# The order of TensorE's work in a step of layer 1's attention: whole-array work, scores on row halves, values on column halves

### What is the reference?

```python
def mla_attention(q_nope, q_rope, k_nope, k_rope, v):
    ...
    def block(args):
        qn, qr, bi = args
        qpos = bi * Q_BLOCK + jnp.arange(Q_BLOCK)
        s = (jnp.einsum('bqhd,bkhd->bhqk', qn, k_nope)
             + jnp.einsum('bqhr,bkr->bhqk', qr, k_rope)).astype(jnp.float32) * scale
        s = jnp.where(chunk_mask(qpos, kpos), s, -jnp.inf)
        p = jax.nn.softmax(s, axis=-1)
        return jnp.einsum('bhqk,bkhd->bqhd', p.astype(v.dtype), v)
```

### What does the change do?

pe_sum loses its first part, which becomes pe_over. In TensorE's program the second group's turn, the two output products of the last unit and pe_over move ahead of pe_scores. In VectorE's program dve_project moves ahead of dve_top. ScalarE's, POOL's and SP's programs stay as they are, and no instruction is added or removed.

```diff
-    def pe_sum(self, e, u, ada):
-        nc, n = self.nc, self.block(u) + 1
+    def pe_over(self, e, u, ada):
+
         if u:
             e.wait_ge(self.mixed, u)
         if u in self.ada_at:
             ada.pe(e, self.ada_at.index(u))
         e.wait_ge(self.inverse, u + 1)
-        nc.tensor.transpose(self.t.ps[:, 6, P:2 * P], self.over[u % 2], self.t.ident[:])
+        self.nc.tensor.transpose(self.t.ps[:, 6, P:2 * P], self.over[u % 2], self.t.ident[:])
+
+    def pe_sum(self, e, u):
+        nc, n = self.nc, self.block(u) + 1
         v = self.values(u // NB)
...
                 if self.U - 4 <= cur < self.U - 1:
                     self.pe_out(e, 0, 0, (range(0, 3), range(3, 6), range(6, NB))[cur - self.U + 4])
+                if len(self.groups(cur)) > 1:
+                    self.pe_turn(e, cur, 1)
+                if cur == self.U - 1:
+                    self.pe_out(e, 0, 1)
+                    self.pe_out(e, 1, 0)
+                self.pe_over(e, cur, ada)
             if far is not None:
                 self.pe_scores(e, far)
...
             if cur is not None:
-                if len(self.groups(cur)) > 1:
-                    self.pe_turn(e, cur, 1)
-                if cur == self.U - 1:
-                    self.pe_out(e, 0, 1)
-                    self.pe_out(e, 1, 0)
-                self.pe_sum(e, cur, ada)
+                self.pe_sum(e, cur)
...
+            if cur is not None and f is not None:
+                self.dve_project(e, f, 7)
             if far is not None:
                 self.dve_top(e, far)
             if cur is not None:
-                if f is not None:
-                    self.dve_project(e, f, 7)
                 if i == 6 and c + 2 < NB:
                     self.dve_weights(e, c + 2)
```

### Where does the old version spend its time?

The page is one execution under the profiler, slowest core; times in us unless marked ns, Lnnn a source line. Parts: engine busy times, 40 slices in busy tenths (PEclk is TensorE's granted clock), DMA queues, the critical chain, the costliest instruction groups (busy, mean ns, idle before and its releaser), DMA issues. The chain is left out here.

```text
span 2485.9 us, 35610 instructions
## 1 busy us (share of the span) xinstructions
PE 2315.6 (93%) x13223; PEld 1794.3 (72%) x13223; DVE 1709.7 (69%) x3279; ACT 1348.4 (54%) x2173; POOL 658.0 (26%) x577
## 2 busy tenths in 40 slices
PE   7999998899998999899998989989983999999998
PEld 6587886555556987677776878767762888888886
DVE  4799995678763226666766365247756888888886
ACT  5546212455554375556565342455553887777874
POOL 2446220011100002667778300002314122112210
PEclk9899998899999999999999989989995999999999
DMA  4121314011003232223333331211126999999995
GB/s 154 28 83 62 87 39 144 18 52 52 26 26 130 79 77 71 79 74 89 88 107 96 127 137 37 103 51 35 52 78 261 391 381 384 398 388 383 384 396 182
DMA packets 163541, 362.38 MB, mean 146 GB/s; under 512 B 34976, under 2 KB 82800, under 8 KB 163372
## 3 DMA queue, kind: packets, MB, share of 16 engines
q1 hardware_dynamic: 149964, 313.80, 34.9%
q0 software_dynamic: 13104, 46.17, 6.8%
q10 hardware_dynamic: 304, 0.15, 0.0%
HBM read 326.47 MB, written 38.86 MB: 147 GB/s over the span
## 5 line engine op out<-in xcount | busy, mean ns | idle before, releaser
L1035 ACT ACTIVATE a_pT<-ps 128x512 f32<-128x512 f32 (+3 forms) x176 | 79.8, 484 | 169.3 <-PE ps L913 168.0
L3819 POOL DMA_INDIRECT out_dram<-m_q,e_token x15 | 34.0, 2267 | 446.0 <-DVE m_q L4017 446.0
L1047 ACT ACTIVATE a_p<-ps,a_stat 128x384 f32<-128x384 f32 (+7 forms) x192 | 129.0, 673 | 19.9 <-DVE a_stat L1126 13.6
L2804 ACT ACTIVATE l_lat<-ps,h_stat 128x384 f32<-128x384 f32 (+7 forms) x128 | 94.2, 741 | 78.4 <-DVE h_stat L2994 40.2
L960 PE MATMUL ps<-l_wo,a_mixT 128*128 128x512 f32 x256 | 119.7, 594 | 0.9 <-DVE a_y L2182 0.9
L2384 POOL TENSOR_TENSOR ada_acc<-ada_acc,ada_w 128x384 f32<-128x384 f32 x112 | 117.1, 1046 | 8.8
L3648 DVE TENSOR_TENSOR x_w2l<-x_raw,x_w2h 128x4096 fp32r<-128x4096 f32 x23 | 101.8, 4425 | 17.9 <-ACT x_w2h L3640 17.9
L2814 ACT ACTIVATE h_pT<-ps 128x512 f32<-128x512 f32 (+2 forms) x192 | 83.5, 490 | 56.1 <-PE ps L2687 56.1
L3648 DVE TENSOR_TENSOR x_w1l<-x_raw,x_w1h 128x4096 fp32r<-128x4096 f32 x23 | 101.8, 4425 | 16.0 <-ACT x_w1h L3640 16.0
L3640 ACT ACTIVATE x_w2h<-x_raw 128x4096 fp32r<-128x4096 f32 x24 | 87.2, 3633 | 42.0 <-PE ps L3856 36.1
L3648 DVE TENSOR_TENSOR x_w0l<-x_raw,x_w0h 128x4096 fp32r<-128x4096 f32 x23 | 101.8, 4425 | 8.3 <-ACT x_w0h L3640 8.0
(11 more groups left out here) (725 smaller groups left out, 7169.6 us busy)
## 6 DMA issues: line engine op xcount, KB each, us to landing
x_raw<-in_w_gate SPq DMA_DIRECT2D x25, 2048.0 KB, 11.3
x_raw<-in_w_down SPq DMA_DIRECT2D x24, 2048.0 KB, 10.9
x_raw<-in_w_up SPq DMA_DIRECT2D x23, 2048.0 KB, 12.0
ada_w<-in_w_ada POOLq DMA_DIRECT2D x64, 384.0 KB, 3.8
m_ufT<-in_w_up SPq DMA_DIRECT2D x9, 2048.0 KB, 12.0
m_ufT<-in_w_down SPq DMA_DIRECT2D x8, 2048.0 KB, 13.0
l_raw<-in_e_w_in SPq DMA_DIRECT2D x28, 512.0 KB, 3.8
m_ufT<-in_w_gate SPq DMA_DIRECT2D x7, 2048.0 KB, 10.2
```

The source lines that it names most:

```text
L1047: nc.scalar.activation(self.p[2 * (u % 2) + side][:, 0:pair.width], self.S(u, side)[:, 0:pair.width], ACT.Exp, bias=self.stat[:, 1, s], sc ...
L2804: self.nc.scalar.activation(p[:, 0:w].rearrange("p (i n) -> p i n", i=2) if w > 512 else p[:, 0:w], self.S(u, side), ACT.Exp, bias=self.st ...
```

### How fast was the old version?

| | |
|---|---|
| median of three runs | 2484.03 us |
| profiled execution: span, first to last instruction | 2485.9 us |
| profiled execution: time outside that span | none is given on the page |
| TensorE busy over the span | 2315.6 us (93%) |
| VectorE, ScalarE, POOL busy | 1709.7, 1348.4, 658.0 us |
| mean granted clock of TensorE | 0.965 of full speed |

### What happened to the run time?

The edit cost 0.83% of the run time.

The changed kernel takes 2507.11 us at the median (2497.28 to 2512.45, four runs), against 2484.0 for the kernel before: a ratio of 1.0083, interval 1.0065 to 1.0100. Beside many runs of the kernel before it gave 2502.82 (2502.12 to 2511.85, five runs), 1.0088, interval 1.0072 to 1.0105. So it is slower by 18 to 23 us. The profiled execution took 2502.18 us, its span is 2500.4. The forecast was 2502.3, slower, in a range of 2489 to 2522.

What follows compares the result with a forecast made beforehand. TensorE bounds layer 1's attention loop (busy 351.1 of 377.3 us). Eight pairs give 18.4, the first pair -1.55, modulation products +1.4: 18.3 us more than the median 2484.03, so 2502.3, range 2489 to 2522.

Steps and rivals of the forecast that it cites:

- The two waits: Waits for dve_out and act_move move ahead of TensorE's scores; gross cost over the loop 24.0 us.
- Over behind dve_out: From scores of block 2 to block 3, pe_over's wait now delays the scores: 4.5 us, a loss of 1.55.
- The second turn behind act_move: From scores of block 7 to block 0, scores wait for ScalarE's moves after the exponentials: 7.9 us, loss 1.65.
- the signs: Profile after: loop idle up some 20 us or more, new waits, projection waits gone, score starts 47 us per pair.
- The gain in the wide steps: Projection waits (7.3 us) go; from scores of block 4 to block 5, 0.46 and 0.1 for the switch saved.
- The switch price: One TensorE array shape change saved per step, 0.1 us (bounds 0 and 0.2), at most 6.2 over 62 steps.
- A: At the start of the scores, dve_out and moves mostly done, only gains stand: faster, 2470.5 us, chance 0.07.
- C: The two big waits come to half and the rows-to-columns switch is free: no change, 2484.1 us, chance 0.10.
- B: Long VectorE operations beside POOL and half clock in five pairs: 15 us more, 2518, chance 0.22.
- The step 3-4: From scores of block 3 to block 4: 0.3 us of the 1.55 lost just before comes back.
- The modulation products: Of 13 groups, two (units 22 and 31) stand in steps where they were covered: +1.4 us in the sum.
- The last pair: Last of eight head pairs, own block order but the same two waits: taken as equal, 2.3 us longer.

Runs made afterwards that it cites:

- e3: Changed kernel with pe_over put back behind the scores, the second turn still ahead of them: 2490.4 us, 1.0022 of the kernel before.
- e5: Changed kernel with dve_out ahead of VectorE's weight and rope splits in the last two steps of a pair: 2499.5 us, 1.0065 of the kernel before.
- the paddings: Changed kernel with eight idle transposes in one step of each of seven pairs, ahead of over (2500.6 us, 1.0063) or behind it (2509.2 us, 1.0093).
- e4: Changed kernel with the second turn put back behind the scores, over still ahead of them: 2490.5 us, 1.0020 of the kernel before.
- e2: Kernel before with only VectorE's edit, dve_project ahead of dve_top, TensorE's order as before: 2476.2 us, 0.9963 of the kernel before.
- e7: Kernel before with dve_project ahead of dve_top, and over moved behind the values, next to the following step's first turn: 2474.3 us, 0.9953.
- e8: e7 with dve_out also ahead of VectorE's weight and rope splits: 2482.7 us, 0.9996 of the kernel before.
- e6: Changed kernel with eight idle transposes ahead of over in one step of each of seven pairs: 2500.6 us, 1.0063 of the kernel before.

### Why was the prediction right, and where it was off?

**The two waits** were the cause. Over behind dve_out: forecast +1.55 at 2-3, measured +1.49 in that pair; e3 to e5 and the paddings show it. The second turn behind act_move: +1.65 forecast at 7-0, measured +1.56; e3 and e4 show it.

**Of the signs** named, the new waits came in the right gaps, the projection waits went, and the starts stand 46.5 us apart in that pair and 48.0 at the mean, for a forecast of 47. One sign missed: TensorE's idle time was to rise by some 20 us or more, and it rose by 15.5. What the new waits added replaced older ones: 7.3 us of the projection and 8.0 of the scores for the exponentials.

**The gain in the wide steps** came nearly as worked out: the projection waits are gone, and 4-5 is 5.47 for a forecast of 5.4. The 0.1 for the switch is not seen there, since in that pair e2 has 5.47 without it.

**The switch price** of 0.1, with bounds 0 and 0.2, holds: 0.20 us from scores to values, 0.15 saved at 0-1 against e3, and 0.14 to 0.16 in two gaps of e7. The rule of the Trainium skill (TensorEngine Tiling (Array Packing), Key Properties) that TensorE drains when the tiling mode changes agrees with these rows, the direct change from rows to columns included.

**The rivals.** The faster one (A, 2470.5) wanted no wait at the new places. They hold 23.5 and 11.4 us of waits, and e3 and e4 each give some half of the time back where one of them is undone. No change (C) wanted these waits at half their size and is out with them. B is taken up under the clock.

**Sizes that were off.** The step 3-4 was forecast at 5.65 and took 4.94 in that pair: I had carried the long copy and rope split of VectorE over from the trace of before, and they came shorter here (0.47 and 0.75 us instead of 1.07 and 1.55), beside other operations of POOL. Over six pairs this gap is 6.20 and 5.85 in the two profiled executions, with before's 6.26, so the forecast -0.3 lies between them. The modulation products: I put the group of unit 22 at the end of the pair, but it stands ahead of the scores of block 2 that begin it (the 1-2 gap before that is 4.40, without such a group 3.73). The last pair was forecast at 2.3 longer; up to its last scores it was 0.4 shorter (37.6 to 37.2), and 1.0 longer (38.5) in the second profiled execution. The kernel before has a long VectorE operation there; that its absence is the reason is argued. Against that, the inner pairs grew by 3.1 and not 2.3, partly through the clock (below). At 2-3 alone they grew by 2.2 and not 1.55, as most of them have no modulation products in that gap of the kernel before, and at 1-2 they became shorter by 0.55 where I had a loss of 0.2. The sum, 18.3, stands beside 19.3 that the loop has lost by its last over transpose (1370.5 to 1389.9). That it is so near is in part luck: errors of either sign in these terms cancel, and one term, the clock, is not in the sum at all.

**The clock.** Rival B had this mechanism at 15 us. Over the first seven pairs the clock was 1.00 in the kernel before and 0.97 in the changed one:

```profile
995.30:1310.20 314.90, 296.39 (x2740) 234.70 (x2740) 213.68 (x573) 186.76 (x454) 220.69 (x242) 1.00 0.31 86
```

```profile
995.80:1330.00 334.20, 300.71 (x2742) 240.69 (x2742) 212.49 (x576) 183.25 (x456) 221.44 (x243) 0.97 0.29 81
```

Of the 19.3 us that these pairs grew, 15.0 are idle time and 4.3 are busy time for the same work. The clock falls four times in them, each time right behind one of the new waits: three times behind the wait at over, or at the modulation products ahead of it, in the gap 2-3 (1.88, 1.88 and 2.24 us, in pairs 4, 5 and 6), once behind the second turn. The first seven pairs of e2 and e3, with over behind the scores, and of e7, with over behind the values, stay at 1.00; e8 has one fall. The same wait does not always bring it. Here is over in pair 5 of the two profiled executions of the changed kernel, with a score product behind it that takes 0.63 us in one and 0.40 in the other:

```profile
1236.38 0.35 PE L2698 MATMUL ps<-ident,l_lat 128*128 128x128 f32 x1 [1.88 <-DVE h_v L3015]
1238.11 0.63 PE L2672 MATMUL ps<-h_krTh,h_qrT 64*128 64x512 f32 x2
```

```profile
1234.09 0.33 PE L2698 MATMUL ps<-ident,l_lat 128*128 128x128 f32 x1 [1.88 <-DVE h_v L3015]
1235.14 0.40 PE L2672 MATMUL ps<-h_krTh,h_qrT 64*128 64x512 f32 x2
```

The gap 3-4 that begins there is 6.47 in the one and 5.39 in the other. The longest fall is at the 7-0 gap of pair 5, after the wait of 1.22 us:

```profile
1269.25 1.03 PE L2687 MATMUL ps<-ident,l_lat 128*128 128x128 f32 x6 [1.22 <-ACT h_pT L2818]
...
1272.38 3.25 PE L2709 MATMUL ps<-h_pT,l_qlT 128*64 128x128 f32 x28
```

```profile
1268.00:1280.00 12.00, 10.78 (x88) 9.60 (x89) 2.81 (x10) 6.41 (x16) 7.93 (x10) 0.72 0.12 34
```

The 28 value products take 3.25 us instead of 1.75, the mean granted clock of that stretch is 0.72, and the two gaps 7-0 and 0-1 are 8.58 and 7.82. At full clock the same two gaps of that pair are 8.44 and 4.91 (e6's profiled execution), so this fall costs some 3 us. Of rival B the falling clock came, at some 4 to 5 us by the busy time and these gaps, and not 15; its long VectorE operations did not, since VectorE's busy time is 212.5 us against 213.7. That the spread of the changed kernel's runs over 15 us has the same cause fits their mean granted clocks, and was not tried by itself. Why the time with the padding ahead lies slightly under both medians of the changed kernel stays open too. In its profiled execution the clock never falls behind over in the first seven pairs, which would fit, but that execution was the slowest of its six (2507.7).

**Behind the loop** I said that nothing gives the time back. The medians fit that, the profiled execution does not: it is 19.3 behind where the modulation is turned (1450.1 to 1469.4), 15.8 by 1608.6 to 1624.4, 14.7 at the first expert products (1905.0 to 1919.7), and TensorE's clock fell in other places there (0.95 against 0.92 from the modulation's turn to the second of these points).

### What carries over to other kernels?

An instruction that waits holds everything behind it on its engine: before moving work ahead of a long stage to save array changes, write down what it waits for, and whether the long stage was the cover of that wait. One change of array shape was worth 0.1 to 0.15 us a step here, the cover 1.5 or more. Idle time of TensorE can cost its clock as well, so a sum of waits alone can come out too low. Reorder toward the side where nothing waits: the same transpose put behind the values saved the change with no wait ahead of the scores, and VectorE's small edit alone gave 8 us.

### What did the runs show of the hardware?

Eight idle transposes put into a wait did not lengthen its gap (4.57 us against 4.59), while the same eight put behind it lengthened it by 1.15. A change from row halves straight to column halves took what the change from row halves to the whole array takes, at each width of the scores (0.20 us for 128 columns, 0.32 for 512). A wait of 1.88 us was followed by a fall of TensorE's clock in one execution and not in the next. And a VectorE operation of 0.81 us took 2.10 when a harmless-looking reorder moved it beside POOL's operations, in a kernel that was 8.4 us longer as a whole.
